# Feed-forward operands placed anew within 256 bytes of SBUF: all weight slots at byte 0, h and the gated tiles at byte 192

## The chip, the cores and the metric

The program runs on one core of one Trainium2 chip. The metric is the device time of one execution in microseconds, the median of three runs. Engines go by their names in the profile: PE is TensorE's matmul, PEld its weight load (LDWEIGHTS), DVE is VectorE, ACT is ScalarE, SP issues the DMAs.

## The reference, cut to what matters

Two blocks of two layers each are computed for 256 tokens of width 1024: attention, a Fourier mixer, a recurrent mixer and a Hyena mixer, and between them seven gated feed-forwards with a hidden width of 2816. All matmuls keep the accuracy of float32. A feed-forward is

```
def swiglu(h, wi, wo):
    a, g = jnp.split(h @ wi, 2, axis=-1)
    return (a * jax.nn.silu(g)) @ wo
```

## The kernel before

A float32 operand is split into a high part that the fp32r format holds and the low rest. A product of two such operands takes three fp32r matmuls: high with high, high with low, low with high. Index 0 is the high part, 1 the low one.

A feed-forward (`FeedForward`, seven of them) has its weights in 33 chunks of 128 partitions x 2048 numbers, 8 KB a partition. They stream through a ring of six raw buffers. ACT copies a chunk's high part into a split slot (line 713), DVE subtracts to make its low part (line 824). There are S = 3 split slots, `wsplit[0..2]`, and chunk c has slot c % 3. `hs` holds the split input h, `hids` the split gated tiles: two parities of the pair, two tiles t in a pair, and high and low, eight tiles of 256 numbers.

PE's order is written out in `FeedForward.pe`:

- **up** (line 539) takes two chunks, 48 matmuls each, 16 k-tiles and halves times three products. The weight is stationary (loaded by LDWEIGHTS), and 256 columns of `hs` are streamed.
- **down** (line 557) takes one chunk, 24 matmuls. A tile of `hids` is stationary, and 512 columns of the weight are streamed.
- **part** (line 567) does the last two down chunks in pieces, 48 matmuls at the end of a feed-forward.

Opening: up with chunks 0 and 1, up with 2 and 3, down with 4. Then a hardware loop of four rounds: up with 5 and 6, down with 7, up with 8 and 9, down with 10, and so on by six. Then up with 29 and 30, and part with 31 and 32. So in the loop an up takes slot 2 and then slot 0, and a down always slot 1; slot 1 is used by an up only for chunk 1; the parts use slot 1 (chunk 31) and slot 2 (chunk 32). In all there are 7 x 1056 = 7392 up matmuls (336 of them on slot 1), 7 x 216 = 1512 down matmuls in 63 downs, and 7 x 48 = 336 part matmuls. `Linear` (line 940, four times) uses the same tensors: a tile of `hs` is stationary, and slot 1 (24 matmuls) and then slot 2 (24 matmuls) are streamed.

LDWEIGHTS of a matmul runs beside the stream of the matmul before it. So at each moment PE reads two places of SBUF: the next stationary tile and the present streamed tile. Call **distance** the byte address of the stationary tile less that of the streamed tile, modulo 256. All strides inside a tensor are multiples of 512 bytes, so the distance is one number for a whole chunk.

`phase` (line 3145) allocates five tensors for each feed-forward phase: slots 0, 1, 2, `hids`, `hs`. Each is 64 numbers (`HOMES`, 256 bytes) longer than needed, and its data begin at its own home, a number of floats from its start. All lengths are multiples of 256 bytes, so the homes alone set the distances. They are (16, 0, 16, 0, 0) in every phase: slots 0 and 2 begin at byte 64, the other three at byte 0.

Other mixers have distances of their own, from where the allocator puts their tensors: in the Hyena projection (line 2795) 64; in line 1303 of the attention 64 with 512 streamed columns; in line 1762 of the recurrent mixer, with 256 streamed columns, three matmuls in turn at 64, 64 and 192 or at 64, 64 and 0.

Of the kernel before, what the change touches and what calls it, by code (L numbers as in the profile page):

```python
# [8 lines left out]
F32 = mybir.dt.float32  # L9
F32R = mybir.dt.float32r  # L10
U32 = mybir.dt.uint32
ALU = mybir.AluOpType
# [3 lines left out]
P = 128  # L16
D = 1024
DT = D // P
T = 256
# [4 lines left out]
CH = 2048  # L24
# [153 lines left out]
S = 3  # L178
# [270 lines left out]
class FeedForward:  # L449
# [37 lines left out]
    def pe(self, pe, nxt=None):  # L487
        core, nc, f, tail, at = self.core, self.core.nc, self.f, self.tail, self.slots.place
# [54 lines left out]
        def down(p, par, c, place, r=0, opening=False):  # L543
            pe.wait_ge(used.sem, r * body + (first + place + 1))
            if opening and not tail.late:
                pe.wait_ge(tail.spread_copied.sem, tail.spread_copied.base + 1)
            if opening and self.own_h:
                pe.wait_ge(self.before.tail.h_act.sem, self.before.tail.h_act.base + 4)
                pe.wait_ge(self.before.tail.h_dve.sem, self.before.tail.h_dve.base + 4)
            w = wsplit[c % S][:, :, :]  # L550
            for t in range(2):

                pe.wait_ge(hid_ready.sem, p * 2 + (hid_ready.base + t + 1))
                for tt in range(TT):
                    for y, x in ((0, 0), (0, 1), (1, 0)):
                        for half in range(2):
                            last = nc.tensor.matmul(core.ps[2 * tt + half][:, :], hids[:, par, t, y, tt * P:tt * P + P],  # L557
                                                    w[:, x, t * D + half * 512:t * D + half * 512 + 512],
                                                    start=(opening and t == 0 and x + y == 0), stop=False,
                                                    skip_group_check=True)  # L560
            last.then_inc(self.multiplied.sem, 1)

        def part(par, c, tt, half, final):
            w = wsplit[c % S][:, :, :]
            for t in range(2):
                for y, x in ((0, 0), (0, 1), (1, 0)):
                    last = nc.tensor.matmul(core.ps[2 * tt + half][:, :], hids[:, par, t, y, tt * P:tt * P + P],  # L567
                                            w[:, x, t * D + half * 512:t * D + half * 512 + 512],
                                            start=False, stop=(final and t == 1 and y == 1), skip_group_check=True)
            return last  # L570
# [83 lines left out]
    def act(self, act, nxt=None):  # L654
# [4 lines left out]
        def hidden_hi(q):  # L659
            act.wait_ge(self.gated.sem, self.gated.base + q + 1)  # L660
            nc.scalar.copy(hids[:, (q // 2) % 2, q % 2, 0, :], mul[:, q % 2, :]).then_inc(self.hid_hi.sem, 1)  # L661

# [28 lines left out]
        for c in range(2 if self.own_h else 1, 3 * PAIRS):  # L691
            if c == 4 and self.own_h:
                before.tail.act_out(act, 4), before.tail.act_out(act, 6)
            q = TILE_OF.get(c - S)
# [47 lines left out]
    def dve(self, dve, nxt=None):  # L742
# [4 lines left out]
        def hidden_lo(q):  # L747
            out = hids[:, (q // 2) % 2, q % 2, :, :]
            dve.wait_ge(self.hid_hi.sem, self.hid_hi.base + q + 1)
            nc.vector.tensor_tensor(out[:, 1, :], mul[:, q % 2, :], out[:, 0, :].bitcast(F32), ALU.subtract)\  # L750
                .then_inc(self.hid_ready.sem, 1)
# [58 lines left out]
        n = 0  # L810
# [2305 lines left out]
def program(nc, a, out):  # L3116
    with ExitStack() as ctx:
# [26 lines left out]
        @contextmanager  # L3144
        def phase(name, size, splits, homes=None):

            with ExitStack() as scope:
# [3 lines left out]
                if splits:  # L3151
                    made = []
                    for n, (home, shape) in enumerate(zip(homes, [[2, CH]] * S + [[2, 2, 2, T], [DT, 2, T]])):
                        size = int(np.prod(shape))
                        v = get(f"split_{n}", [P, HOMES + size], F32R)[:, home:home + size]
                        axes = "abcd"[:len(shape)]
                        made.append(v.rearrange(f"p ({' '.join(axes)}) -> p {' '.join(axes)}", **dict(zip(axes, shape))))
                    space["splits"] = dict(wsplit=made[:S], hids=made[S], hs=made[S + 1])
                top[0] = 0
# [63 lines left out]
        def first_block():  # L3223
# [9 lines left out]
            cx, xm, xn = rows, o, hc.rearrange("p j t -> p (j t)").rearrange("p (t n) -> p t n", t=TT)  # L3233
            with phase("ffn_0", 5120, True, (16, 0, 16, 0, 0)):
                f, spread, mix = ffn_space()
# [15 lines left out]
            with phase("attention", 10320, False), nc.sbuf_tensor("attention_gap", [P, 48], F32), \  # L3251
# [8 lines left out]
                core.stage_done()  # L3260
            with phase("ffn_1", 5120, True, (16, 0, 16, 0, 0)):
                f, spread, mix = ffn_space()
# [15 lines left out]
            with phase("fourier", 2048, False):  # L3278
# [4 lines left out]
                core.stage_done()  # L3283
            with phase("ffn_2", 5120, True, (16, 0, 16, 0, 0)):
                f, spread, mix = ffn_space()
# [84 lines left out]
        with phase("late", 2048, False):  # L3370
# [3 lines left out]
            with nc.sbuf_tensor("hyena_tables", [P, 6656], F32) as hyena_tables:  # L3374
                tables = carve_tables(hyena_tables)
                with phase("ffn_3", 8192, True, (16, 0, 16, 0, 0)):
                    f, spread, mix = ffn_space()
# [10 lines left out]
                with phase("hyena", 23360, False), nc.sbuf_tensor("hyena_h_split", [P, DT, 2, T], F32R) as hyena_hs:  # L3388
                    early = hyena_mixer(y, hyena_hs, tables)
            with phase("ffn_4", 8192, True, (16, 0, 16, 0, 0)):  # L3390
                f, spread, mix = ffn_space()
# [191 lines left out]
```

## Time and profile before

| | us |
|---|---|
| median of three runs | 2164.35 (2164.25 to 2166.41) |
| the profiled execution's own time | 2164.93 |
| its span, first to last instruction | 2163.1 |
| PE busy in the span | 2080.6 |
| up matmuls (line 539), busy | 886.2 |
| down matmuls (line 557), busy | 356.5 |
| part matmuls (line 567), busy | 78.7 |

The start of a matmul is recorded, its end is modelled, and matmuls overlap in the record: one is shown as 281 ns long while the next starts after 118 ns. So the pace of a stretch is read from a merged row of the timeline: the stretch's length less one matmul's own duration, divided by the number of matmuls less one.

### The profile page before, as it was taken

To read this page: it belongs to the slowest core of one execution; us is meant where nothing else is said; L and a number is where in the kernel's file an instruction comes from. 1 tells how busy PE (TensorE), PEld (TensorE's weight loads), DVE (VectorE), ACT (ScalarE), POOL (GpSimd) and SP (SyncE) were. 2 spreads that over 40 slices of the span, in tenths; PEclk is the share of its full clock that TensorE was granted. 3 is DMA by queue.
4 is the path that set the end of the run, shared out by engine and by line. 5 is a ranking of instruction groups with operands and counts; after the bars stand their busy time and mean duration, and the time that the engine had idled before them with its cause. 6 is when DMAs were issued, how large, how long until landed. Compare 5 with 4: busy or idle time off the path is not lost. (4 is left out here: it accounts for less than half of the span.)

```text
span 2163.1 us, 37769 instructions
## 1 busy us (share of the span) xinstructions
PE 2080.6 (96%) x16084; PEld 1871.0 (86%) x16084; DVE 1604.8 (74%) x2297; ACT 968.3 (45%) x1331; POOL 6.8 (0%) x9
## 2 busy tenths in 40 slices
PE   6999999999999999999999899999999999999998
PEld 5899999887899999977999688988799986768997
DVE  3877877777788788775987778776787786666455
ACT  3444534437544454444444466544454453225433
POOL 0000000000000000000000000001000000000000
PEclk9999999999999999999999999999999999999999
DMA  9866588430699768833988212300388822205540
GB/s 391 333 250 252 224 321 340 165 117 1 236 355 373 304 264 325 324 136 146 367 333 309 67 59 77 129 13 3 127 353 353 325 100 90 103 39 215 200 180 38
DMA packets 65814, 450.99 MB, mean 208 GB/s; under 512 B 7959, under 2 KB 9112, under 8 KB 12696
## 3 DMA queue, kind: packets, MB, share of 16 engines
q1 hardware_dynamic: 65688, 449.24, 53.8%
q8 instruction: 88, 1.44, 0.3%
q14 instruction: 38, 0.31, 0.0%
HBM read 448.16 MB, written 1.05 MB: 208 GB/s over the span
## 5 line engine op out<-in xcount | busy, mean ns | idle before, releaser
L539 PEld LDWEIGHTS banks<-ffn_split 128*128 128x128 f32 x7392 | 881.3, 189 | 16.1 <-DVE ffn_split L630 4.7
L539 PE MATMUL banks<-ffn_split 128*128 128x256 f32 x7392 | 886.2, 281 | 8.7 <-DVE ffn_split L651 6.5
L824 DVE TENSOR_TENSOR ffn_split<-weight_ring,ffn_split 128x2048 fp32r<-128x2048 f32 x223 | 510.4, 2289 | 228.4 <-ACT ffn_split L713 228.3
L713 ACT CAST ffn_split<-weight_ring 128x2048 fp32r<-128x2048 f32 x223 | 425.4, 1908 | 171.5 <-PE banks L557 160.3
L557 PE MATMUL banks<-ffn_split 128*128 128x512 f32 x1512 | 356.5, 391 | 2.7 <-DVE ffn_split L750 2.5
L557 PEld LDWEIGHTS banks<-ffn_split 128*128 128x128 f32 x1512 | 280.6, 189 | 59.2 <-DVE ffn_split L750 2.9
L677 ACT ACTIVATE ffn_arena<-banks 128x256 f32<-128x256 f32 x154 | 59.3, 385 | 474.6 <-PE banks L539 474.6
L780 DVE CUSTOM_DVE_ANT_0 weight_ring<-weight_ring,first_arena,cols 128x1024 f32<-128x1024 f32 x196 | 240.6, 1281 | 0.4 <-ACT first_arena L723 0.4
L121 ACT CAST weight_ring_split<-weight_ring 128x2048 fp32r<-128x2048 f32 x38 | 72.3, 1909 | 54.2 <-DMA weight_ring<-in_weights 36.3
L127 DVE TENSOR_TENSOR weight_ring_split<-weight_ring,weight_ring_split 128x2048 fp32r<-128x2048 f32 x37 | 84.4, 2286 | 11.1 <-ACT weight_ring_split L121 10.7
L764 DVE TENSOR_TENSOR ffn_arena<-banks,ffn_arena 128x256 f32<-128x256 f32 x154 | 64.9, 422 | 35.9 <-ACT ffn_arena L677 32.7
L567 PE MATMUL banks<-ffn_split 128*128 128x512 f32 x336 | 78.7, 393 | 0.0
L661 ACT CAST ffn_split<-ffn_arena 128x256 fp32r<-128x256 f32 x154 | 61.8, 402 | 35.9 <-DVE ffn_arena L764 35.9
L2795 PE MATMUL banks<-hyena_h_split,weight_ring_split 128*128 128x256 f32 x576 | 72.4, 287 | 2.9 <-DVE hyena_h_split L3042 2.9
L2795 PEld LDWEIGHTS banks<-hyena_h_split,weight_ring_split 128*128 128x128 f32 x576 | 69.0, 192 | 7.2 <-issue 7.2
L567 PEld LDWEIGHTS banks<-ffn_split 128*128 128x128 f32 x336 | 62.6, 188 | 13.8
L750 DVE TENSOR_TENSOR ffn_split<-ffn_arena,ffn_split 128x256 fp32r<-128x256 f32 x154 | 64.2, 417 | 3.3 <-ACT ffn_split L661 3.3
L780 DVE CUSTOM_DVE_ANT_0 weight_ring<-weight_ring,ffn_arena,cols 128x1024 f32<-128x1024 f32 x44 | 53.9, 1281 | 0.2 <-ACT ffn_arena L723 0.2
L940 PE MATMUL banks<-ffn_split 128*128 128x512 f32 x192 | 45.0, 393 | 0.6 <-DVE ffn_split L977 0.6
L316 ACT ACTIVATE small<-small,selector 128x1 f32<-128x1 f32 x22 | 6.5, 295 | 86.0 <-DVE small L363 46.7
L940 PEld LDWEIGHTS banks<-ffn_split 128*128 128x128 f32 x192 | 35.8, 188 | 8.3 <-DVE ffn_split L977 0.7
L383 DVE TENSOR_TENSOR ffn_arena<-banks,ffn_arena 128x512 f32<-128x512 f32 x44 | 30.1, 684 | 17.3 <-PE banks L567 12.4
(410 smaller groups left out, 2480.9 us busy)
## 6 DMA issues: line engine op xcount, KB each, us to landing
weight_ring<-in_weights SPq DMA_DIRECT2D x407, 1024.0 KB, 5.2
first_arena<-in_norm_rows SPq DMA_DIRECT2D x12, 512.0 KB, 7.2
first_arena<-in_c_rows SPq DMA_DIRECT2D x4, 512.0 KB, 11.0
first_arena<-in_ctx_rows SPq DMA_DIRECT2D x2, 1024.0 KB
h<-in_ctx SPq DMA_DIRECT2D x1, 1024.0 KB, 17.8
side<-in_x SPq DMA_DIRECT2D x1, 1024.0 KB
x<-in_x_rows SPq DMA_DIRECT2D x1, 1024.0 KB
hyena_tables<-in_hy_filt SPq DMA_DIRECT2D x1, 1024.0 KB
```

What stands on the lines that cost most here:

```text
L121: self.nc.scalar.copy(self.ring_split[:, (g + 1) % NSLOT, :], raw)\
L127: engine.tensor_tensor(self.ring_split[:, g % NSLOT, :], self.wbuf[:, g % NSLOT, :], high, ALU.subtract)\
L539: last = nc.tensor.matmul(bank[:, half * T:half * T + T], w[:, x, sl], hs[:, k, y, :], start=(k == 0 and x + y == 0), stop=(k == DT - 1 an ...
L557: last = nc.tensor.matmul(core.ps[2 * tt + half][:, :], hids[:, par, t, y, tt * P:tt * P + P], w[:, x, t * D + half * 512:t * D + half * 5 ...
L567: last = nc.tensor.matmul(core.ps[2 * tt + half][:, :], hids[:, par, t, y, tt * P:tt * P + P], w[:, x, t * D + half * 512:t * D + half * 5 ...
L713: nc.scalar.copy(wsplit[c % S][:, 0, :], raw).then_inc(self.split_hi.sem, 1)
L750: nc.vector.tensor_tensor(out[:, 1, :], mul[:, q % 2, :], out[:, 0, :].bitcast(F32), ALU.subtract)\
L764: nc.vector.tensor_tensor(mul[:, q % 2, :], value, sg[:, q % 2, :], ALU.mult)\
L780: last = nc.vector.tensor_tensor_reduce(w if v == len(vectors) - 1 else f["junk"][t], w, c, 1.0, bias[:, t:t + 1], ALU.mult, ALU.add, out[ ...
L824: nc.vector.tensor_tensor(wsplit[c % S][:, 1, :], core.wbuf[:, (self.first + at(c)) % NSLOT, :], wsplit[c % S][:, 0, :].bitcast(F32), ALU. ...
L940: last = nc.tensor.matmul(core.ps[2 * tt + half][:, :], hs[:, i, y, tt * P:tt * P + P], w[:, x, i * 512:i * 512 + 512], start=False, stop= ...
L2795: last = nc.tensor.matmul(core.ps[c % 2][:, j * T:j * T + T], w[:, k * 2 * P + j * P:k * 2 * P + j * P + P], hs[:, k, y, :], start=(part + ...
```

## The change

Each phase now gets its homes by kind. All three weight slots have home 0. Each of the eight gated tiles is a piece of its own, 320 numbers apart, with home 48 (byte 192). `h` has home 48 too. The allocation order changes with it: the gated tiles come first, then the slots, then `h`. The distances, before and after:

| where | before | after |
|---|---|---|
| up, slots 0 and 2 | 64 | 64 |
| up, slot 1 (chunk 1) | 0 | 64 |
| down, slot 1 | 0 | 192 |
| part and Linear, slot 1 | 0 | 192 |
| part and Linear, slot 2 | 192 | 192 |
| first load of an up, beside the last stream of a down (slot to slot) | 64 | 0 |
| first load of a down, beside the last stream of an up | 0 | 0 |

No engine has an instruction more, less, or in another place; only addresses differ. The core of the diff (the other phases have the same two lines changed as ffn_0, and lines 567, 661 and 750 take the tiles in the same way):

```diff
-nc.tensor.matmul(core.ps[2 * tt + half][:, :], hids[:, par, t, y, tt * P:tt * P + P],
+nc.tensor.matmul(core.ps[2 * tt + half][:, :], hids[par][t][y][:, tt * P:tt * P + P],
...
-        def phase(name, size, splits, homes=None):
+        def phase(name, size, splits, weight_homes=(), hidden_homes=(), h_home=0):
...
-                    made = []
-                    for n, (home, shape) in enumerate(zip(homes, [[2, CH]] * S + [[2, 2, 2, T], [DT, 2, T]])):
-                        size = int(np.prod(shape))
-                        v = get(f"split_{n}", [P, HOMES + size], F32R)[:, home:home + size]
-                        axes = "abcd"[:len(shape)]
-                        made.append(v.rearrange(f"p ({' '.join(axes)}) -> p {' '.join(axes)}", **dict(zip(axes, shape))))
-                    space["splits"] = dict(wsplit=made[:S], hids=made[S], hs=made[S + 1])
+                    room = get("hidden_split", [P, 8 * (T + HOMES)], F32R)
+                    tiles = [room[:, n * (T + HOMES) + home:n * (T + HOMES) + home + T]
+                             for n, home in enumerate(hidden_homes)]
+                    hids = [[tiles[4 * par + 2 * t:4 * par + 2 * t + 2] for t in range(2)] for par in range(2)]
+                    wsplit = [get(f"weights_split_{n}", [P, HOMES + 2 * CH], F32R)[:, home:home + 2 * CH]
+                              .rearrange("p (x c) -> p x c", x=2) for n, home in enumerate(weight_homes)]
+                    hs = get("h_split", [P, HOMES + DT * 2 * T], F32R)[:, h_home:h_home + DT * 2 * T]
...
-            with phase("ffn_0", 5120, True, (16, 0, 16, 0, 0)):
+            with phase("ffn_0", 5120, True, (0, 0, 0), (48, 48, 48, 48, 48, 48, 48, 48), 48):
```

## Rows read from the trace of the kernel before

**Rows 1.** The page: busy time of the engines, and the granted clock by slices.

```profile
PE 2080.6 (96%) x16084; PEld 1871.0 (86%) x16084; DVE 1604.8 (74%) x2297; ACT 968.3 (45%) x1331; POOL 6.8 (0%) x9
PEclk9999999999999999999999999999999999999999
```

**Rows 2.** The page's groups for feed-forward matmuls: busy us, mean ns | idle before.

```profile
L539 PE MATMUL banks<-ffn_split 128*128 128x256 f32 x7392 | 886.2, 281 | 8.7 <-DVE ffn_split L651 6.5
L557 PE MATMUL banks<-ffn_split 128*128 128x512 f32 x1512 | 356.5, 391 | 2.7 <-DVE ffn_split L750 2.5
```

**Rows 3.** Timeline, up matmuls: start us, length us, count (feed-forwards one and two).

```profile
79.13 5.83 PE L539 MATMUL banks<-ffn_split 128*128 128x256 f32 x50
...
231.84 5.62 PE L539 MATMUL banks<-ffn_split 128*128 128x256 f32 x48
...
237.18 4.00 PE L539 MATMUL banks<-ffn_split 128*128 128x256 f32 x32
...
268.27 6.05 PE L539 MATMUL banks<-ffn_split 128*128 128x256 f32 x50
```

**Rows 4.** Weight loads by line: 237.4 to 240, 264 to 268, 80 to 84 us.

```profile
L539 PEld LDWEIGHTS banks<-ffn_split 128*128 128x128 f32 x23 | 2.8, 192 | 0.0
...
L539 PEld LDWEIGHTS banks<-ffn_split 128*128 128x128 f32 x35 | 4.2, 189 | 0.0
...
L539 PEld LDWEIGHTS banks<-ffn_split 128*128 128x128 f32 x37 | 4.3, 188 | 0.0
```

**Rows 5.** Timeline, matmuls with 512 streamed columns: down, part, Linear, attention.

```profile
274.16 5.63 PE L557 MATMUL banks<-ffn_split 128*128 128x512 f32 x24
...
410.05 11.31 PE L567 MATMUL banks<-ffn_split 128*128 128x512 f32 x48
...
556.35 4.47 PE L940 MATMUL banks<-ffn_split 128*128 128x512 f32 x19
...
560.43 1.09 PE L940 MATMUL banks<-ffn_split 128*128 128x512 f32 x4
...
561.36 4.97 PE L940 MATMUL banks<-ffn_split 128*128 128x512 f32 x21
...
439.19 2.03 PE L1303 MATMUL banks<-attention_h_low,weight_ring_split 128*128 128x512 f32 x8
```

**Rows 6.** Timeline, two chunks of the Hyena projection, distance 64 in both.

```profile
1798.24 5.15 PE L2795 MATMUL banks<-hyena_h_split,weight_ring_split 128*128 128x256 f32 x44
...
1807.13 5.11 PE L2795 MATMUL banks<-hyena_h_split,weight_ring_split 128*128 128x256 f32 x42
```

**Rows 7.** Timeline, line 1762: first and last row of two stretches.

```profile
1293.00 0.39 PE L1762 MATMUL banks<-weight_ring_split,ab_h_split 128*128 128x256 f32 x2
...
1296.74 0.39 PE L1762 MATMUL banks<-weight_ring_split,ab_h_split 128*128 128x256 f32 x2
...
1298.13 0.40 PE L1762 MATMUL banks<-weight_ring_split,ab_h_split 128*128 128x256 f32 x2
...
1301.66 0.40 PE L1762 MATMUL banks<-weight_ring_split,ab_h_split 128*128 128x256 f32 x2
```

**Rows 8.** A loop's stretch: busy us by engine, PEclk, DMA, GB/s; longest waits there.

```profile
262.90:402.70 139.80, 139.80 (x1010) 132.14 (x1009) 110.00 (x127) 56.93 (x57) 0.00 (x0) 1.00 0.84 324
...
DVE ffn_split L824 <- ACT ffn_split L713: 29.0, 16, 2.3
...
ACT ffn_split L713 <- PE banks L557: 22.4, 9, 2.7
```

More of the change, by code:

```diff
@@ L556, in down @@
                         for half in range(2):
-                            last = nc.tensor.matmul(core.ps[2 * tt + half][:, :], hids[:, par, t, y, tt * P:tt * P + P],
+                            last = nc.tensor.matmul(core.ps[2 * tt + half][:, :], hids[par][t][y][:, tt * P:tt * P + P],
                                                     w[:, x, t * D + half * 512:t * D + half * 512 + 512],
@@ L566, in part @@
                 for y, x in ((0, 0), (0, 1), (1, 0)):
-                    last = nc.tensor.matmul(core.ps[2 * tt + half][:, :], hids[:, par, t, y, tt * P:tt * P + P],
+                    last = nc.tensor.matmul(core.ps[2 * tt + half][:, :], hids[par][t][y][:, tt * P:tt * P + P],
                                             w[:, x, t * D + half * 512:t * D + half * 512 + 512],
@@ L660, in hidden_hi @@
             act.wait_ge(self.gated.sem, self.gated.base + q + 1)
-            nc.scalar.copy(hids[:, (q // 2) % 2, q % 2, 0, :], mul[:, q % 2, :]).then_inc(self.hid_hi.sem, 1)
+            nc.scalar.copy(hids[(q // 2) % 2][q % 2][0], mul[:, q % 2, :]).then_inc(self.hid_hi.sem, 1)
         def copy_low(q):
@@ L747, in hidden_lo @@
         def hidden_lo(q):
-            out = hids[:, (q // 2) % 2, q % 2, :, :]
+            high, low = hids[(q // 2) % 2][q % 2]
             dve.wait_ge(self.hid_hi.sem, self.hid_hi.base + q + 1)
-            nc.vector.tensor_tensor(out[:, 1, :], mul[:, q % 2, :], out[:, 0, :].bitcast(F32), ALU.subtract)\
+            nc.vector.tensor_tensor(low, mul[:, q % 2, :], high.bitcast(F32), ALU.subtract)\
                 .then_inc(self.hid_ready.sem, 1)
@@ L3151, in phase @@
                 if splits:
-                    made = []
-                    for n, (home, shape) in enumerate(zip(homes, [[2, CH]] * S + [[2, 2, 2, T], [DT, 2, T]])):
-                        size = int(np.prod(shape))
-                        v = get(f"split_{n}", [P, HOMES + size], F32R)[:, home:home + size]
-                        axes = "abcd"[:len(shape)]
-                        made.append(v.rearrange(f"p ({' '.join(axes)}) -> p {' '.join(axes)}", **dict(zip(axes, shape))))
-                    space["splits"] = dict(wsplit=made[:S], hids=made[S], hs=made[S + 1])
+                    room = get("hidden_split", [P, 8 * (T + HOMES)], F32R)
[5 more added lines that the diff above has]
+                    hs = get("h_split", [P, HOMES + DT * 2 * T], F32R)[:, h_home:h_home + DT * 2 * T]
+                    space["splits"] = dict(wsplit=wsplit, hids=hids,
+                                           hs=hs.rearrange("p (k y t) -> p k y t", k=DT, y=2))
                 top[0] = 0
@@ L3260, in first_block @@
                 core.stage_done()
-            with phase("ffn_1", 5120, True, (16, 0, 16, 0, 0)):
+            with phase("ffn_1", 5120, True, (0, 0, 0), (48, 48, 48, 48, 48, 48, 48, 48), 48):
                 f, spread, mix = ffn_space()
@@ L3283, in first_block @@
                 core.stage_done()
-            with phase("ffn_2", 5120, True, (16, 0, 16, 0, 0)):
+            with phase("ffn_2", 5120, True, (0, 0, 0), (48, 48, 48, 48, 48, 48, 48, 48), 48):
                 f, spread, mix = ffn_space()
@@ L3375, in program @@
                 tables = carve_tables(hyena_tables)
-                with phase("ffn_3", 8192, True, (16, 0, 16, 0, 0)):
+                with phase("ffn_3", 8192, True, (0, 0, 0), (48, 48, 48, 48, 48, 48, 48, 48), 48):
                     f, spread, mix = ffn_space()
@@ L3389, in program @@
                     early = hyena_mixer(y, hyena_hs, tables)
-            with phase("ffn_4", 8192, True, (16, 0, 16, 0, 0)):
+            with phase("ffn_4", 8192, True, (0, 0, 0), (48, 48, 48, 48, 48, 48, 48, 48), 48):
                 f, spread, mix = ffn_space()
```

## The prediction

> **What bounds the kernel now.** I read the page first. PE is busy for 96% of the span, and the granted clock is at its upper level, 2.4 GHz, in every slice [rows 1]. The feed-forwards hold most of it: their up and down matmuls alone are busy for 886.2 + 356.5 us, with 8.7 and 2.7 us of waits [rows 2]. Then I read one loop's stretch by engine: of 139.80 us PE is busy for all 139.80, DVE for 110.00, ACT for 56.93. The waits there run the other way: ACT waits 22.4 us for a down to free a slot, and DVE 29.0 us for ACT [rows 8]. So in the loops PE's pace sets the time, and DVE has some 30 us of room in 140. A nanosecond on every up matmul is worth 7392 ns; on every down matmul, 1512 ns.
>
> Then the pace itself, from merged timeline rows: length less one matmul's own duration (0.28 us for an up, 0.39 us for 512 columns), by the count less one. Equal up matmuls go at three paces [rows 3]:
>
> - (6.05 - 0.28) / 49 = 117.8 ns in the loops, slots 2 and 0, distance 64.
> - (4.00 - 0.28) / 31 = 120.0 ns in chunk 1, slot 1, distance 0.
> - (5.83 - 0.28) / 49 = 113.3 ns, again slots 2 and 0 at distance 64, but in the first feed-forward's chunks 5 and 6.
>
> The weight loads beside them differ in step: 192 ns at 120.0, 189 on average at 117.8, 188 at 113.3 [rows 4]. Nothing but addresses differs between chunk 1 and its neighbours, so I take it that a load and a stream hinder each other by where they read. But the distance is not all: at 64 there are **two paces**, a free one (113.3) and a slow one (117.8), each of which keeps itself up once entered. Two Hyena chunks show the same: (5.15 - 0.28) / 43 = 113.3 and (5.11 - 0.28) / 41 = 117.8, both at 64 and both after a wait [rows 6]. What came before chooses between them. After the zeros of chunk 1, and after every down at distance 0, the ups go at 117.8; chunk 0, which follows a tail, runs at (5.62 - 0.28) / 47 = 113.6 [rows 3].
>
> The Trainium skill (page "TensorE: Matmul & The Clock Gate", section "Step-by-step: what each phase is for") says that TensorE has two independent SBUF read ports and that loading the next weights takes no read bandwidth from the running matmul. By that rule the change would alter nothing and the time would stay at 2164; the three paces of equal matmuls speak against it.
>
> **The change part by part.** No instruction is added, removed or moved, no wait is added, and the queues keep their order. Only distances change.
>
> Down, 0 to 192. The pace at 0 in the loop is (5.63 - 0.39) / 23 = 227.8, its first steps included [rows 5]. `Linear` has both distances on equal work: slot 1, distance 0, settles at (4.47 - 0.39) / 18 = 226.7; slot 2, distance 192, at (4.97 - 0.39) / 20 = 229.0, after three steps of (1.09 - 0.39) / 3 = 233.3 [rows 5]. So a down of 24 goes from 24 x 227.8 = 5.467 us to 3 x 233.3 + 21 x 229.0 = 5.509 us: +0.042 us, and 63 of them +2.6 us, all on the path. Bounds: no change below; above, the 512-column matmuls at distance 64 in the attention, (2.03 - 0.39) / 7 = 234 [rows 5]. I take 229.0, the row that has this very distance.
>
> Parts. Before, distances 0 and 192 alternate, and the 48 go at (11.31 - 0.39) / 47 = 232.3, with a wait at their head [rows 5]. With 192 throughout they go at 229.0 at best, -3.3 x 336 = -1.1 us, and at 232.3 at worst. I take -0.5 us. `Linear`'s slot 1 goes from 226.7 to 229.0: 4 x 24 x 2.3 = +0.2 us.
>
> Chunk 1, 0 to 64: 336 matmuls from 120.0 to 117.8, -0.7 us; to 113.3 at best, -2.2 us. If the free pace of chunk 0 then lasts through chunks 2 and 3 as well, another 624 x 4.5 ns = -2.8 us goes (13 chunks of 48, since chunk 3 of the first feed-forward is one of the fast ones).
>
> The loops' ups keep distance 64. They change only if the way in from a down leaves them in the free pace. That is the open question: 18 chunks of 48 in seven feed-forwards, less the two that are free now, are 5952 matmuls at 4.5 ns, 26.8 us. For the slow pace: the slot-to-slot distance becomes 0, so the first load of each up meets the last stream of a down at the distance that goes with 192-ns loads, and zeros have always led into 117.8. For the free pace: in line 1762 the turn 64, 64, 192 goes at (1296.74 - 1293.00) / 33 = 113.3, the turn 64, 64, 0 at (1301.66 - 1298.13) / 30 = 117.7 [rows 7], so 192 beside 64 can be free where 0 was not. That is another order of loads, with no down between. I hold the slow pace for likelier, since the zero stands right at the way in, and take 0 for this term.
>
> Sum: +2.6 - 0.5 + 0.2 - 0.7 = +1.6 us. The profiled execution took 2164.93 us, which makes 2166.5; it stands 0.6 us above the median of the runs, so from the median 2166.0. ACT and DVE write the same tiles at other bytes; nothing in the rows prices that, and with 30 us of room in a loop of 140 [rows 8] it stays hidden unless DVE takes a quarter longer.
>
> **The rivals.**
>
> *The ups fall into the free pace.* Then -26.8 us, and 63 ways in at the price that chunk 0 shows, 5.62 - 0.28 - 47 x 0.1133 = 0.015 us each, +0.9 us; chunks 1 to 3 bring -5.0 instead of -0.7; downs, parts and Linear as above, +2.3. Sum -28.6, from the median 2136. DVE's 110.00 us still fit in a loop shortened by some 4 us [rows 8]. For it: rows 3, 6 and 7 show that 64 can be free. Against it: after downs in the loop it never was, except once in the first feed-forward.
>
> *Half of it.* A way in can also alternate, as the Hyena chunks do [rows 6]. With half the ups free: 1.6 - 13.4 - 2 + 0.5 is about -13, so 2151.
>
> *Slower: the downs never settle.* The eight gated tiles now start at other places, and the down alternates halves between matmuls, which Linear does not. If its pace at 192 is the 234 of the attention row: 1512 x (234 - 227.8) = +9.4, parts +0.6, Linear +0.7, chunk 1 -0.7: 2174. It decides from a down pace of about 231.3, where 1512 x 3.5 = 5.3 us less the other 1.0 us is the 4.3 us of 0.2%. Against it: slot 2 of Linear settled within four steps.
>
> *The distance does nothing.* Then 2164; against it the paces of chunk 1 and of Linear's two slots.
>
> **How the numbers follow.** Ups stay slow and downs go at 229: 0.45, 2166, by itself 2162 (chunks 1 to 3 free as well, -4.3) to 2169. No effect: 0.05, 2164. Free pace: 0.25, 2136. Half: 0.10, 2151. Downs unsettled: 0.15, 2174. About 0.2%, 4.3 us, is what a measurement of this kernel can tell from no change. So faster 0.35 (free and half), same 0.50, slower 0.15. The range must take in the free pace, and leaves out the slower rival: 2134 to 2170.
>
> **What would show it.** The merged timeline rows decide each step. Right would be: the loops' ups at 117.8, the downs at 229 with loads of 188 ns, chunk 1 at 117.8 or less, and PE still without waits in the loops. Wrong would be: ups at 113.3 in the loops (the time drops by up to 29 us), downs above 231, ups at 120, or new waits of PE for DVE.

## The result, and the profile after

The changed kernel takes 2144.49 us (median of six runs, 2137.70 to 2151.08) against 2164.70 for the kernel before (six runs, 2164.15 to 2166.41): a ratio of 0.9904, with a 95% interval of 0.9886 to 0.9922. It is 1% faster. The forecast was 2166, no change; its range reached down to 2134, for a rival that it held for less likely. The runs also lie further apart: 13.4 us, against 2.3 here for the kernel before and 7.3 in 25 of its runs beside the first experiments.

The page after, feed-forward matmuls in the columns of [rows 2] (L567: the parts):

```profile
PE 2065.0 (96%) x16084; PEld 1853.2 (86%) x16084; DVE 1602.6 (75%) x2297; ACT 967.2 (45%) x1331; POOL 6.8 (0%) x9
...
L539 PE MATMUL banks<-ffn_h_split,ffn_weights_split 128*128 128x256 f32 x7392 | 868.4, 279 | 9.8 <-DVE ffn_h_split L651 6.5
...
L557 PE MATMUL banks<-ffn_weights_split,ffn_hidden_split 128*128 128x512 f32 x1512 | 358.7, 393 | 2.7 <-DVE ffn_hidden_split L750 2.5
...
L567 PE MATMUL banks<-ffn_weights_split,ffn_hidden_split 128*128 128x512 f32 x336 | 78.3, 392 | 0.0
```

The profiled execution took 2151.08 us with a span of 2149.3, 13.8 less than before. The ups give 17.8 us back (886.2 to 868.4), the downs cost 2.2 more (356.5 to 358.7), the parts 0.4 less; PE's idle time grew by 1.8. The counts are the same, and the time is in the pace of the ups.

The timeline after (start us, length us, ..., count), first loop ups of feed-forward 1 and a down; openings of 2 and 3 (chunks 1 to 3); ups and a down of 6. Feed-forwards are numbered from 0, in the order of the program:

```profile
268.66 5.60 PE L539 MATMUL banks<-ffn_h_split,ffn_weights_split 128*128 128x256 f32 x48
274.10 5.66 PE L557 MATMUL banks<-ffn_weights_split,ffn_hidden_split 128*128 128x512 f32 x24
...
577.33 16.61 PE L539 MATMUL banks<-ffn_h_split,ffn_weights_split 128*128 128x256 f32 x144 [0.18 <-DVE ffn_weights_split L824]
...
767.52 17.23 PE L539 MATMUL banks<-ffn_h_split,ffn_weights_split 128*128 128x256 f32 x144 [0.17 <-DVE ffn_weights_split L824]
...
1987.98 5.82 PE L539 MATMUL banks<-ffn_h_split,ffn_weights_split 128*128 128x256 f32 x48
1993.63 5.68 PE L557 MATMUL banks<-ffn_weights_split,ffn_hidden_split 128*128 128x512 f32 x24
```

Worked out as in the forecast, feed-forward 1 has its ups at (5.60 - 0.28) / 47 = 113.2 ns, and 6 at (5.82 - 0.28) / 47 = 117.9. These answer to [rows 3]: the loops' 117.8 is still there, but not everywhere. In this execution feed-forwards 1, 2, 4 and 5 are free in every loop up, and 0, 3 and 6 slow in every one from chunk 5 on. No feed-forward alternates. Chunk 1's 120.0 is gone; with chunks 2 and 3 it goes at (16.61 - 0.28) / 143 = 114.2 in feed-forward 2 and (17.23 - 0.28) / 143 = 118.5 in 3, the first steps after a wait for DVE included. The downs are at (5.66 - 0.39) / 23 = 229.1 and (5.68 - 0.39) / 23 = 230.0.

Weight loads beside free and slow ups, from the view of line 539 (count: shortest/median/longest ns):

```profile
L539 PEld LDWEIGHTS banks<-ffn_h_split,ffn_weights_split x37: 187/188/188, 269.3 to 273.4; 128*128 128x128 f32 x37
...
L539 PEld LDWEIGHTS banks<-ffn_h_split,ffn_weights_split x36: 187/188/192, 1988.3 to 1992.5; 128*128 128x128 f32 x36
```

So the 189 of [rows 4] is a mean of two lengths. Taken one by one in the trace, every third load takes 192 ns at the slow pace and the others 188; at the free pace none does.

The loop of [rows 8] again, and DVE's wait in it:

```profile
262.90:402.70 139.80, 139.80 (x1037) 131.84 (x1036) 112.56 (x132) 59.44 (x60) 0.00 (x0) 1.00 0.84 326
...
DVE ffn_weights_split L824 <- ACT ffn_weights_split L713: 27.2, 16, 2.4
```

PE is busy for the whole stretch as before and now does more in it, a free loop being shorter; DVE's share rises from 110.00 to 112.56 us and it still waits for ACT. No engine has taken PE's place.

### The profile page after: what moved, and what is told of

Same layout as the page of the kernel before. It is cut to its first block and busy times, and to the rows that moved or that the text cites. A ratio compares the mean times of both kernels' runs of the same rounds, so it can differ in the third digit from the quotient of the medians.

```text
span 2149.3 us, 37769 instructions
## 1 busy us (share of the span) xinstructions
PE 2065.0 (96%) x16084; PEld 1853.2 (86%) x16084; DVE 1602.6 (75%) x2297; ACT 967.2 (45%) x1331; POOL 6.8 (0%) x9
## 5 line engine op out<-in xcount | busy, mean ns | idle before, releaser
L539 PEld LDWEIGHTS banks<-ffn_h_split,ffn_weights_split 128*128 128x128 f32 x7392 | 863.9, 189 | 17.7 <-DVE ffn_weights_split L824 4.7
L539 PE MATMUL banks<-ffn_h_split,ffn_weights_split 128*128 128x256 f32 x7392 | 868.4, 279 | 9.8 <-DVE ffn_h_split L651 6.5
L824 DVE TENSOR_TENSOR ffn_weights_split<-weight_ring,ffn_weights_split 128x2048 fp32r<-128x2048 f32 x223 | 510.7, 2290 | 220.1 <-ACT ffn_weights_split L713 219.9
L713 ACT CAST ffn_weights_split<-weight_ring 128x2048 fp32r<-128x2048 f32 x223 | 424.7, 1904 | 170.5 <-PE banks L557 158.4
L557 PE MATMUL banks<-ffn_weights_split,ffn_hidden_split 128*128 128x512 f32 x1512 | 358.7, 393 | 2.7 <-DVE ffn_hidden_split L750 2.5
L557 PEld LDWEIGHTS banks<-ffn_weights_split,ffn_hidden_split 128*128 128x128 f32 x1512 | 280.3, 189 | 61.1 <-DVE ffn_hidden_split L750 3.1
L661 ACT CAST ffn_hidden_split<-ffn_arena 128x256 fp32r<-128x256 f32 x154 | 61.9, 402 | 44.0 <-DVE ffn_arena L764 44.0
L567 PE MATMUL banks<-ffn_weights_split,ffn_hidden_split 128*128 128x512 f32 x336 | 78.3, 392 | 0.0
L2795 PE MATMUL banks<-hyena_h_split,weight_ring_split 128*128 128x256 f32 x576 | 72.6, 287 | 2.9 <-DVE hyena_h_split L3042 2.9
L567 PEld LDWEIGHTS banks<-ffn_weights_split,ffn_hidden_split 128*128 128x128 f32 x336 | 62.4, 188 | 13.5
L750 DVE TENSOR_TENSOR ffn_hidden_split<-ffn_arena,ffn_hidden_split 128x256 fp32r<-128x256 f32 x154 | 64.5, 419 | 3.3 <-ACT ffn_hidden_split L661 3.3
L940 PE MATMUL banks<-ffn_weights_split,ffn_h_split 128*128 128x512 f32 x192 | 45.0, 394 | 0.6 <-DVE ffn_weights_split L977 0.6
L940 PEld LDWEIGHTS banks<-ffn_weights_split,ffn_h_split 128*128 128x128 f32 x192 | 35.8, 188 | 8.4 <-DVE ffn_weights_split L977 0.7
L383 DVE TENSOR_TENSOR ffn_arena<-banks,ffn_arena 128x512 f32<-128x512 f32 x44 | 30.1, 684 | 15.6 <-PE banks L567 11.1
```

The lines of the kernel that those rows point to most:

```text
L539: last = nc.tensor.matmul(bank[:, half * T:half * T + T], w[:, x, sl], hs[:, k, y, :], start=(k == 0 and x + y == 0), stop=(k == DT - 1 an ...
L557: last = nc.tensor.matmul(core.ps[2 * tt + half][:, :], hids[par][t][y][:, tt * P:tt * P + P], w[:, x, t * D + half * 512:t * D + half * 5 ...
L567: last = nc.tensor.matmul(core.ps[2 * tt + half][:, :], hids[par][t][y][:, tt * P:tt * P + P], w[:, x, t * D + half * 512:t * D + half * 5 ...
L713: nc.scalar.copy(wsplit[c % S][:, 0, :], raw).then_inc(self.split_hi.sem, 1)
L750: nc.vector.tensor_tensor(low, mul[:, q % 2, :], high.bitcast(F32), ALU.subtract)\
L824: nc.vector.tensor_tensor(wsplit[c % S][:, 1, :], core.wbuf[:, (self.first + at(c)) % NSLOT, :], wsplit[c % S][:, 0, :].bitcast(F32), ALU. ...
```

## The experiments

All kernels are the changed kernel with other homes, compared with the kernel before on the same chip. Where phases differ, feed-forwards 0 and 1 share phase `ffn_0`, 2 and 3 `ffn_1`; 4, 5 and 6 have `ffn_2`, `ffn_3` and `ffn_4`. "Slot to slot" is the distance of slots 0 and 2 from slot 1.

**First theory.** At distance 64 an up has two paces, each of which keeps itself up. A down at 0 leads to the slow one, a down at 192 hands the pace on. The opening picks it. The rivals: the slot-to-slot zero did it, or chunk 1 without its zero, or the new places of the gated tiles.

### The allocation alone

```diff
-with phase("ffn_0", 5120, True, (0, 0, 0), (48, 48, 48, 48, 48, 48, 48, 48), 48):
+with phase("ffn_0", 5120, True, (16, 0, 16), (0, 0, 0, 0, 0, 0, 0, 0), 0):
```

(and so in the other four phases)

> The changed kernel's allocation (the gated tiles in eight pieces, ahead of the slots and h) with the old distances: slots 0 and 2 at byte 64, all the rest at byte 0. Theory (only distances count): every step as in the kernel before, ups at 117.8 ns in the loops, chunk 1 at 120.0, downs at 227.8, so 2164 to 2165 us. Rival (the tiles' new places did it): feed-forwards at 113.3 ns as in the changed kernel, 2138 to 2151 us.

Measured: 2164.99 us, ratio 1.0005 (0.9994 to 1.0016); ups busy for 886.0 us, against 886.2 before. The places of the tiles and the order of allocation do nothing that this run can tell. The distances are left.

### The down put back to 0

```diff
-with phase("ffn_0", 5120, True, (0, 0, 0), (48, 48, 48, 48, 48, 48, 48, 48), 48):
+with phase("ffn_0", 5120, True, (0, 0, 0), (0, 0, 0, 0, 0, 0, 0, 0), 48):
```

> The changed kernel with the gated tiles alone put back to byte 0: down 0 instead of 192, up 64 and slot to slot 0 as in the change (the first load of a down beside the last stream of an up goes from 0 to 64). Theory (ups at 64 have two paces, each kept up once entered; a down at 192 hands the pace on, a down at 0 always leads to the slow one): every loop at 117.8 ns, downs at 227.8 or less, chunk 1 no longer at 120.0, 2160 to 2165 us. Rival (slot to slot 0, or chunk 1 without its zero, makes the ups free): feed-forwards at 113.3 as in the changed kernel, less about 2.6 us on the downs, 2135 to 2149 us.

Measured: 2162.86 us, ratio 0.9990 (0.9979 to 1.0002). The timeline of feed-forward 2: chunks 1 to 3, the first down, the next ups.

```profile
579.72 16.61 PE L539 MATMUL banks<-ffn_h_split,ffn_weights_split 128*128 128x256 f32 x144 [0.18 <-DVE ffn_weights_split L824]
596.16 5.62 PE L557 MATMUL banks<-ffn_weights_split,ffn_hidden_split 128*128 128x512 f32 x24
601.62 9.59 PE L539 MATMUL banks<-ffn_h_split,ffn_weights_split 128*128 128x256 f32 x80
```

The opening is free, row for row that of the changed kernel, and behind one down at 0 the ups go at (9.59 - 0.28) / 79 = 117.8. Feed-forwards 2 to 6 all do this. So the gain needs the gated tiles at byte 192; slot-to-slot 0 and a chunk 1 without its zero bring almost nothing by themselves.

The place of the gated tiles sets two distances, though. With them at 0 the first load of a down, beside the last stream of an up, goes from 0 to 64 as well. The four distances are tied: that of a down's first load is down less slot to slot plus up, modulo 256. With the up at 64 no run can move just one of the other three, so whether it is the down's own distance that counts or that of its first load stays open. Where the text below names a down's distance, the first load goes with it.

### Slot to slot put back to 64, and chunk 1 with it to 0

```diff
-with phase("ffn_0", 5120, True, (0, 0, 0), (48, 48, 48, 48, 48, 48, 48, 48), 48):
+with phase("ffn_0", 5120, True, (16, 0, 16), (48, 48, 48, 48, 48, 48, 48, 48), 0):
```

> The changed kernel with slot to slot put back to 64: slots 0 and 2 at byte 64, slot 1 and h at byte 0, the gated tiles at byte 192. Up 64 and down 192 as in the change, chunk 1 at 0 again, the first load of a down beside the last stream of an up at 192. Theory (the down at 192 hands the pace on, and the opening picks it): chunk 1 at 120.0 ns leads into 117.8, and the downs at 192 then keep it, so nearly every feed-forward slow from chunk 2 on, 2162 to 2168 us; a wait after chunk 1 may pick anew, and then some feed-forwards are free. Rival (a down at 192 is enough by itself): free and slow feed-forwards mixed as in the changed kernel, 2138 to 2152 us. Rival (slot to slot 0 is what counts): every loop slow, and a free pace lost at each down, 2165 to 2168 us; the trace tells this from the theory by whether a free up, where there is one, is still free behind a down.

Measured: 2165.23 us, ratio 1.0012 (0.9998 to 1.0025). Feed-forward 1 (up 5 and 6, down 7), then 2 (down 4, up 5 and 6):

```profile
256.40 11.05 PE L539 MATMUL banks<-ffn_h_split,ffn_weights_split 128*128 128x256 f32 x96
267.30 5.66 PE L557 MATMUL banks<-ffn_weights_split,ffn_hidden_split 128*128 128x512 f32 x24
...
588.92 5.76 PE L557 MATMUL banks<-ffn_weights_split,ffn_hidden_split 128*128 128x512 f32 x24
594.53 11.47 PE L539 MATMUL banks<-ffn_h_split,ffn_weights_split 128*128 128x256 f32 x96
```

Two feed-forwards have a wait of PE between chunk 1 and the loops: 0 waits 2.5 us for gated tiles inside its first down, 1 waits 1.0 us for weights behind chunk 1. Both are free in all loops, (11.05 - 0.28) / 95 = 113.4. The other five come out of chunk 1's zero slow and stay so, (11.47 - 0.28) / 95 = 117.8. Free survives the downs here, so slot-to-slot 0 isn't needed for it. But the slow downs are not those of the change: (5.76 - 0.39) / 23 = 233.5 ns, not 230. There was more to a slow pace than its speed.

### Other distances for the ups

```diff
-with phase("ffn_3", 8192, True, (0, 0, 0), (48, 48, 48, 48, 48, 48, 48, 48), 48):
+with phase("ffn_3", 8192, True, (0, 0, 0), (48, 48, 48, 48, 48, 48, 48, 48), 32):
```

(h_home 16, 56, 40, 32 and 24 in the five phases)

> The changed kernel with h at another place in each phase, slots at byte 0 and gated tiles at byte 192 throughout: up distance 192 in feed-forwards 0 and 1, 32 in 2 and 3, 96 in 4, 128 in 5, 160 in 6. Theory (two paces are a thing of distance 64): at other distances one steady pace each; 128, the farthest from 0, at 113.3 ns as the free pace, 32 between 117.8 and 120.0, 192 as the mirror of 64 with its two paces. Rival (distance counts only by whether it is 0): 113.3 or 117.8 at every one of them, by chance of the opening. Time by the theory some 2140 to 2155 us; it is not what this run is for.

Measured: 2172.85 us, one run. Feed-forwards 2 (distance 32) and 5 (distance 128), ups behind a down:

```profile
602.15 11.52 PE L539 MATMUL banks<-ffn_h_split,ffn_weights_split 128*128 128x256 f32 x96
...
1596.87 3.40 PE L539 MATMUL banks<-ffn_h_split,ffn_weights_split 128*128 128x256 f32 x27
```

That is (11.52 - 0.28) / 95 = 118.3 and (3.40 - 0.28) / 26 = 120.0; 96 gave 118.7 and 160 gave 120.0. At 192 the loops went at 117.8, with one free pair of chunks in an opening. My guess that 128, the farthest from 0, would be free was wrong. None of these showed a better pace than the free one of 64.

### Other distances for the downs, and for slot to slot

```diff
-with phase("ffn_1", 5120, True, (0, 0, 0), (48, 48, 48, 48, 48, 48, 48, 48), 48):
+with phase("ffn_1", 5120, True, (0, 0, 0), (16, 16, 16, 16, 16, 16, 16, 16), 48):
```

(hidden_homes 56, 16, 32, 40 and 24 in the five phases)

> The changed kernel with the gated tiles at another place in each phase; slots at byte 0 and h at byte 192 throughout, so up 64 and slot to slot 0 everywhere. Down distance 224 in feed-forwards 0 and 1, 64 in 2 and 3, 128 in 4, 160 in 5, 96 in 6. Theory (each down distance maps the pace of the up before it on that of the up behind: 0 leads to slow, 192 hands on): some distance may lead to free, and there every up from chunk 5 on is at 113.3 ns whatever the opening picked; I expect none with a down cheaper than 229 ns a step, and 64 at 233 to 234. Rival (any distance but 0 hands on): each feed-forward keeps the pace its opening picked. Time 2140 to 2170 us; the paces are what the run is for.

Measured: 2160.44 us, one run. Feed-forward 2 (down 64): up 5 and 6, down 7, up 8 and 9, down 10. Then feed-forward 4 (down 128): up 1 to 3, down 4, up 5 and 6.

```profile
605.37 11.47 PE L539 MATMUL banks<-ffn_h_split,ffn_weights_split 128*128 128x256 f32 x96
616.68 5.76 PE L557 MATMUL banks<-ffn_weights_split,ffn_hidden_split 128*128 128x512 f32 x24
622.28 11.06 PE L539 MATMUL banks<-ffn_h_split,ffn_weights_split 128*128 128x256 f32 x96
633.18 5.75 PE L557 MATMUL banks<-ffn_weights_split,ffn_hidden_split 128*128 128x512 f32 x24
...
1030.66 17.23 PE L539 MATMUL banks<-ffn_h_split,ffn_weights_split 128*128 128x256 f32 x144 [0.16 <-DVE ffn_weights_split L824]
1047.73 5.74 PE L557 MATMUL banks<-ffn_weights_split,ffn_hidden_split 128*128 128x512 f32 x24
1053.31 10.94 PE L539 MATMUL banks<-ffn_h_split,ffn_weights_split 128*128 128x256 f32 x95
```

At 64 the ups alternate, 117.8 and 113.5, down by down. At 128 a slow opening becomes free behind the first down, (10.94 - 0.28) / 94 = 113.4. At 224 every loop is slow; at 160 and 96 the openings were free and stayed so. So a down maps the pace before it on the pace behind it, and there are more maps than "resets" and "hands on".

```diff
-with phase("ffn_3", 8192, True, (0, 0, 0), (48, 48, 48, 48, 48, 48, 48, 48), 48):
+with phase("ffn_3", 8192, True, (0, 8, 0), (56, 56, 56, 56, 56, 56, 56, 56), 48):
```

(slot 1 at 32, 16, 56, 8 and 24, the gated tiles 48 above it modulo 64)

> The changed kernel with slot 1 and the gated tiles moved together in each phase; slots 0 and 2 at byte 0 and h at byte 192, so up 64 (slots 0 and 2) and down 192 everywhere. Slot to slot 128 in feed-forwards 0 and 1 (chunk 1 at 192), 192 in 2 and 3 (chunk 1 at 128), 32 in 4 (chunk 1 at 32), 224 in 5 (chunk 1 at 96), 160 in 6 (chunk 1 at 160). Theory (the down hands the pace on whatever the slot-to-slot distance is, and chunk 1 with the wait at its head picks it): one pace for all loop ups of a feed-forward, 113.3 or 117.8. Rival (slot-to-slot 0 and 64 are what lets a free pace live): slow loops wherever it is neither. A place where chunk 1 always leads to free would be worth having; I give that one chance in four. Time 2138 to 2170 us.

Measured: 2153.42 us, one run. With slot to slot 128 and 192 the loops are slow, out of openings both slow and free; with 32 and 160 free ones stay free; with 224, feed-forward 5, a slow opening becomes free behind the first down. "Hands on whatever the slot-to-slot distance is" fell: the map belongs to the pair of down and slot-to-slot distance.

### The changed kernel again

> The changed kernel itself once more. Theory (each feed-forward's opening picks its pace anew in each execution): other feed-forwards are slow in this profile than the three of the first one (0, 3, 6), and the runs spread over some 13 us, from 2137.5 with none slow in steps of 3.6 us for each slow one; median 2140 to 2150. Rival (the pace goes with the place in the program): 0, 3 and 6 slow again, and runs close together.

Measured: 2143.44 us, ratio 0.9884 (0.9865 to 0.9902), runs from 2138.99 to 2151.77. Feed-forwards 3 and 5 were slow in the loops this time.

> The changed kernel once more, beside the version with 0 and 224 on the same chip. Theory (openings pick by chance): 1 to 4 of the seven feed-forwards slow in the profile, runs from 2137.5 to 2152, median 2142 to 2148. Rival (the pace goes with the place in the program): 3 slow in each profile, as in the two so far.

Measured: 2142.95 us, ratio 0.9890 (0.9873 to 0.9907), runs from 2137.73 to 2150.21. Now 0 and 6 were slow. The place in the program isn't what decides. And feed-forward 3 did what the first theory has no word for; chunks 1 to 3, down 4, up 5:

```profile
764.68 17.23 PE L539 MATMUL banks<-ffn_h_split,ffn_weights_split 128*128 128x256 f32 x144 [0.18 <-DVE ffn_weights_split L824]
781.74 5.76 PE L557 MATMUL banks<-ffn_weights_split,ffn_hidden_split 128*128 128x512 f32 x24
787.34 2.90 PE L539 MATMUL banks<-ffn_h_split,ffn_weights_split 128*128 128x256 f32 x24
```

The opening is as slow as that of feed-forward 3 in the first profile, 17.23 us. But the down runs at (5.76 - 0.39) / 23 = 233.5, and the ups behind it are free, (2.90 - 0.28) / 23 = 113.9.

**Second theory.** The single loads tell the two slow openings apart. The three products of a k-tile come in turn: high weight by high h, high by low, low by high. Mean length of the load of each, over ten k-tiles of chunk 3 or 5 (ns):

| where | high·high | high·low | low·high | behind the next down |
|---|---|---|---|---|
| changed kernel, feed-forward 3, first and second profile | 187.7 | 187.7 | 192.0 | the same again |
| changed kernel, feed-forward 3, third profile | 192.0 | 187.8 | 187.7 | free |
| slot to slot 64, feed-forwards 2 to 6 | 192.0 | 187.7 | 187.7 | the same again |
| kernel before, loops | 187.7 | 192.0 | 187.7 | the same again |

So the slow pace has three kinds, by the product whose load takes 192 ns. A kernel's down and slot-to-slot distances map free and the three kinds on one another. In the changed kernel free leads to free, the third kind to the third, the first to free; the second kind was not seen there. Of the 15 openings of feed-forwards 2 to 6 in the three profiles 7 picked free, 5 the third kind and 3 the first; such feed-forwards take 181.3, 185.7 and 182.1 us from their first matmul to the start of their last.

A wait inside a down can pick anew too: in the first profile feed-forward 0 has a free opening, PE waits 2.5 us for gated tiles in the first down, and the ups behind it are of the third kind.

The product only names the place in a count of three. The Hyena projection does not take its products in threes: of the 48 matmuls of a chunk the first 32 take the high weight, with high and low h in turn, and the last 16 the low weight with high h. Yet in its slow chunk of [rows 6], from the fifth load to the end, every third load takes 192 ns and the others 187 or 188.

### The test: chunk 1 alone back at 0

In every kernel that has it, chunk 1 at 0 led into the first kind where no wait followed. Then, by the second theory, the very zero that the forecast took for the root of the slow pace should make the changed kernel free.

```diff
+def slot_of(wsplit, c):
+    return wsplit[S if c == 1 and len(wsplit) > S else c % S]
...
-                w, bank = wsplit[(c + t) % S][:, :, :], core.ps[4 + 2 * par + t]
+                w, bank = slot_of(wsplit, c + t)[:, :, :], core.ps[4 + 2 * par + t]
...
-with phase("ffn_0", 5120, True, (0, 0, 0), (48, 48, 48, 48, 48, 48, 48, 48), 48):
+with phase("ffn_0", 5120, True, (0, 0, 0, 48), (48, 48, 48, 48, 48, 48, 48, 48), 48):
```

(likewise where ACT and DVE write chunk 1, and in `ffn_1`, `ffn_2` and `ffn_4`)

> The changed kernel with chunk 1 alone put back to distance 0: a fourth slot at byte 192, that only chunk 1 uses, in the phases of feed-forwards 0 to 4 and 6 (5 has no room for it and keeps the change). Up 64 elsewhere, down 192, slot to slot 0. Theory (the slow pace has three kinds, by which of the three products carries the 192-ns load; chunk 1 at 0 leaves the kind with it on the first product, high by high, as in the kernel before; a down at 192 with slot to slot 0 runs at 233.3 ns behind that kind and leads it to free, while it hands on free, and hands on the kind with the third product): feed-forwards 2, 3, 4 and 6, which have no wait of PE behind chunk 1, go 120.0 in chunk 1, 117.8 in chunks 2 and 3, 5600 ns in the first down, and then at 113.3 to 113.9 in every loop; 182 us each. 0, 1 and 5 by chance, so 2139 to 2150 us. Rival (the step of the forecast: zeros lead into 117.8, and the downs only hand on): 2, 3, 4 and 6 slow to the end, 186 us each, and 2153 to 2165 us in all.

Measured: 2147.18 us (2140.25 to 2151.94), ratio 0.9915 (0.9888 to 0.9941). Feed-forward 2: most of chunk 1, chunks 2 and 3, down 4, up 5 and 6. Then 5, which had no room for the fourth slot: chunks 1 to 3, down 4, up 5.

```profile
573.80 5.44 PE L539 MATMUL banks<-ffn_h_split,ffn_weights_split 128*128 128x256 f32 x44
579.20 11.47 PE L539 MATMUL banks<-ffn_h_split,ffn_weights_split 128*128 128x256 f32 x96
590.63 5.76 PE L557 MATMUL banks<-ffn_weights_split,ffn_hidden_split 128*128 128x512 f32 x24
596.23 11.06 PE L539 MATMUL banks<-ffn_h_split,ffn_weights_split 128*128 128x256 f32 x96
...
1557.11 17.23 PE L539 MATMUL banks<-ffn_h_split,ffn_weights_split 128*128 128x256 f32 x144 [0.17 <-DVE ffn_weights_split L824]
1574.17 5.67 PE L557 MATMUL banks<-ffn_weights_split,ffn_hidden_split 128*128 128x512 f32 x24
1579.68 5.58 PE L539 MATMUL banks<-ffn_h_split,ffn_weights_split 128*128 128x256 f32 x46
```

Chunk 1 goes at (5.44 - 0.28) / 43 = 120.0, chunks 2 and 3 at 117.8 with the 192-ns load on the first product, the down at 233.5, and the ups then at (11.06 - 0.28) / 95 = 113.5. Feed-forwards 2, 3, 4 and 6 all do this, 182.2 us each; 0 and 1 were free too. Feed-forward 5 picked the third kind and stayed slow, (5.58 - 0.28) / 45 = 117.8. The second theory holds where it was tested.

### Can the pick be taken out of chance?

```diff
-with phase("ffn_0", 5120, True, (0, 0, 0), (48, 48, 48, 48, 48, 48, 48, 48), 48):
+with phase("ffn_0", 5120, True, (0, 56, 0), (40, 40, 40, 40, 40, 40, 40, 40), 48):
```

(and so in the other four phases)

> The changed kernel with slot 1 at byte 224 and the gated tiles at byte 160 in every phase, slots 0 and 2 at byte 0 and h at byte 192: up 64 (slots 0 and 2), down 192, slot to slot 32, chunk 1 at 32. Theory (what an opening leaves decides, and a down at 192 hands it on): chunk 1 at 32 goes at 118.3 ns in a pattern of its own and left the free pace behind it in the one feed-forward that showed it, so all seven are free from chunk 2 on, in every run: 2138 to 2141 us with runs within some 4 us of one another, against 2138 to 2152 for the changed kernel. Rival (the one look was luck, the wait at chunk 1's head picks here too): free and slow ones mixed, runs spread over 13 us as before, median 2143 to 2148.

Measured: 2149.14 us (2141.70 to 2156.37), ratio 0.9923 (0.9905 to 0.9941). Five feed-forwards are free; 4 came slow out of chunk 1, and 1 became slow at a down with a wait in it. The single look in the survey of slots was luck, as the rival had it.

```diff
-with phase("ffn_1", 5120, True, (0, 0, 0), (48, 48, 48, 48, 48, 48, 48, 48), 48):
+with phase("ffn_1", 5120, True, (0, 8, 0), (8, 8, 8, 8, 8, 8, 8, 8), 48):
```

(down 0 everywhere; slot 1 and the gated tiles at 56, 8, 24, 40 and 60 in the five phases)

> Down distance 0 in every feed-forward, up 64 on slots 0 and 2, and the slot-to-slot distance (chunk 1 has 64 less it) by phase: 32 in feed-forwards 0 and 1, 224 in 2 and 3, 160 in 4, 96 in 5, 16 in 6. Theory (the way from a down at 0 back into the ups depends on the slot-to-slot distance too: it always led to 117.8 at 64 and at 0, but other values have led slow ups to free behind a down at 192): at one of them at least the loops' ups are at 113.3 ns behind downs of 226.7 to 227.8. Rival (a down at 0 always leads to the slow pace): 117.8 in every loop. Time 2138 to 2168 us; the paces are what the run is for.

Measured: 2148.36 us, one run. With 32 feed-forwards 0 and 1 are slow; with 224 (2 and 3) and 160 (4) slow openings become free, with 96 (5) a free one stays free, with 16 (6) the ups alternate. So "a down at 0 leads to slow" was no rule either. 224 was then put into every phase:

> The changed kernel with slot 1 and the gated tiles at byte 32 in every phase, slots 0 and 2 at byte 0 and h at byte 192: up 64 (slots 0 and 2), down 0, slot to slot 224, chunk 1 at 96. Theory (a way back from the downs can also lead to one pace whatever came before; at 0 and 224 it led to free out of slow openings in both feed-forwards that had it): every loop up from chunk 5 on at 113.3 to 113.7 ns in all seven, downs of 5473 ns, 181.9 us for a feed-forward with a slow opening, so 2138 to 2143 us with runs close together. Rival (chance here too): some feed-forwards slow throughout, runs spread, median above 2146.

Measured: 2142.74 us (2141.58 to 2143.73), ratio 0.9899 (0.9882 to 0.9915). Feed-forward 2: chunks 2 and 3, down 4, up 5 and 6, down 7.

```profile
580.34 11.47 PE L539 MATMUL banks<-ffn_h_split,ffn_weights_split 128*128 128x256 f32 x96
591.76 5.66 PE L557 MATMUL banks<-ffn_weights_split,ffn_hidden_split 128*128 128x512 f32 x24
597.26 11.06 PE L539 MATMUL banks<-ffn_h_split,ffn_weights_split 128*128 128x256 f32 x96
608.16 5.63 PE L557 MATMUL banks<-ffn_weights_split,ffn_hidden_split 128*128 128x512 f32 x24
```

In the one profile openings are slow or free, and the ups from chunk 5 on are free in all seven. The runs lie within 2.2 us of one another, where the changed kernel's on the same chip lay within 12.5; the medians, 2142.74 and 2142.95, are the same. By these four runs each it is the steadier version, not a faster one: its chunk 1, at 96, goes at 117 to 120 ns, and slow openings cost 0.5 us each.

## Why the forecast was wrong

- **The bound and the two paces: right.** PE without waits sets the loops' time, a nanosecond on the ups is worth 7.4 us, and 113.3 and 117.8 are the two paces at distance 64. What the change gained, it gained by moving ups from one to the other.
- **The loops' ups, taken as 0: the step that failed.** The forecast said that "zeros have always led into 117.8" and that "the zero stands right at the way in", meaning the slot-to-slot distance. But the zeros in its rows were whole runs at 0, the 48 matmuls of chunk 1 and the 24 of a down. The slot-to-slot distance of the kernel before was 64, so no row had shown what a single first load of an up at 0 does. The change shows it: free ups live through nine downs at 192 with the slot-to-slot zero at each way in. The other zeros don't lead to slow as a rule either. Free openings were lost behind one down at 0 with slot to slot 0, but with 224 slow ones became free, and chunk 1 at 0 led the changed kernel to free loops. What stands in place of the step is the map: down 192 with slot to slot 0 keeps free, keeps the third kind and frees the first.
- **What the ups gave.** Four of seven feed-forwards were free in the first profile, 4 x 18 chunks x 48 x 4.5 ns = 15.6 us by the pace, of the 17.8 of line 539. Step by step within the chunks their loops gave 14.2, as the first five steps behind a down still take 117 to 123 ns; chunks 1 to 3 gave 3.6, and feed-forward 0 lost 0.4 in chunks 5 and 6, which had been free before. How many are free differs between executions: 4, 5 and 5 of the seven in the three profiles of the changed kernel.
- **The Hyena chunks of [rows 6]: misread.** The forecast has both "after a wait". The timeline of the kernel before has no wait at either:

```profile
1797.48 6.02 PE L2795 MATMUL banks<-hyena_h_split,weight_ring_split 128*128 128x256 f32 x48
1803.34 3.59 PE L2820 MATMUL banks<-hyena_tables,hyena_arena 128*128 128x512 f32 x8
1806.37 6.22 PE L2795 MATMUL banks<-hyena_h_split,weight_ring_split 128*128 128x256 f32 x48
```

A free chunk, eight other matmuls, a slow chunk: the pace had changed across a run of matmuls, as it does across a down.

- **The rivals.** The free pace (2136) is near the fastest runs, 2137.7, of which there is no profile. "Half of it" (2151) had a size near the profiled run, but its mechanism, alternation from up to up, is not what happens here; it does happen with a down at 64. The forecast looked for one pace for the whole kernel, where each feed-forward has its own, picked anew in each execution.
- **Downs: right.** Forecast 5.509 us each; measured step by step 5.494 in free feed-forwards and 5.513 in those of the third kind, against 5.467 before. Line 557 grew by 2.2 us, forecast 2.6. The slower rival's 234 exists, 5.600 us behind the first kind, but in the changed kernel at one down only, the first.
- **Parts and Linear: right in size.** Parts 78.7 to 78.3, forecast -0.5. Linear 45.0 before and after, forecast +0.2.
- **Chunk 1: right, within its bounds.** It takes the pace of its surroundings, 113.3 or 117.8.
- **"The distance does nothing": fell.** With the gated tiles put back to byte 0 the same instructions take 2162.86 us instead of some 2144, and ups go at 120.0 ns at distance 0 where 64 gives 113.3 or 117.8. The Trainium skill (page "TensorE: Matmul & The Clock Gate", section "Step-by-step: what each phase is for") states that loading the next weights takes no read bandwidth from the running matmul. By that alone the addresses would not matter, and these runs don't agree: 2162.86 against some 2144 us. By what path a load and a stream hinder each other, no run shows.

What stays open: why distance 64 has a free and a slow pace at all, and what picks. In the 15 openings the step from the first matmul after chunk 1's wait to the second was 225 or 226 ns wherever the third kind followed, and 221 to 224 where free or the first kind did; that is a correlation, and no run forced it. The runs' spread isn't the feed-forwards' alone either. The Hyena projection, at 64 as well, was busy for 72.6 us in the first profile of the change and for 74.2 in the second, and that second execution was no faster (2151.77 against 2151.08) though it had one slow feed-forward less.

## What to carry to other kernels

Where PE is the bound, and equal matmuls show two paces, look at what the run before left behind, not at the distance of the run alone: list the transitions and the single loads, since means hide the kinds. Before a forecast that rests on "X always led to Y", see whether the X of the rows is the X of the change; here whole runs of matmuls at 0 stood in for the single first load of an up at 0. And weigh a placement by the whole cycle, opening, up, down and back: one that returned to the good pace from both starts that were seen, free and the second kind, as down 0 with slot to slot 224 did, is steady where one that only keeps it is left to what the openings pick.

## What the runs showed of the hardware that was not expected

- The slow pace of an up has a memory: every third load takes 192 ns instead of 188, and its place in the count of three can last for a whole feed-forward, 185 us long, through downs and loop rounds. The count is of loads, not of products: the Hyena projection keeps it through products that come in twos.
- A down of 24 equal matmuls took from 5.440 us (distance 0) to 5.611 us (distance 96), and in the changed kernel 5.494, 5.513 or 5.600 us by the kind of the ups before it.
- Among the ups of the feed-forwards the free pace was seen only at 64 and, for one pair of chunks, at 192. Farther is not better: 128 and 160 gave 120.0 ns in the loops, as slow as chunk 1 at 0.
